# Three dense PSUM banks and five small ones in the last stage of a hybrid decoder layer

## The chip, the cores and the metric

The kernel runs on one core of a Trainium2 chip. The metric is device time in microseconds (us) of one execution; a comparison uses the median of several executions. The engines are TensorE (PE, with its weight loads PEld), VectorE (DVE), ScalarE (ACT), GpSimd (POOL) and SyncE (SP), which here only issues DMAs.

## The reference, cut to what matters

One layer of a decoder is applied to a prompt of 2048 tokens and to 8 sequences of 4 new tokens. After an RMS norm, one projection feeds three mixers side by side; their outputs go through an output projection and are added to the residual; an MLP with a squared ReLU follows.

```python
u = rmsnorm(h, W['norm_mix_g'][l])
proj = u @ W['w_in'][l]                       # 2048+32 tokens, 2824 columns
oa, _ = banded_attention(qa, ka, va, 128, 1, tab_a, sinks)          # mixer A
for window, dil in ((128, 1), (512, 4), (2048, 16)):                 # mixer C
    o, s = dilated_banded_attention(qc, kc, vc, window, dil, tab_c)
y, h_last = ssd_chunked(xs, dt, A, bm, cm, h0)                       # mixer B, chunks of 128
h = h + mixed @ W['w_out'][l]
h = h + square(relu(rmsnorm(h) @ W['w_up'][l])) @ W['w_down'][l]
```

## The kernel before, in words

Four stages run one after another; the change touches only the last, `core` (from about 676 us of the span to its end). Every dense product is taken in three float16 matmuls (high by high, high by low, low by high), so one dense unit of 512 tokens is 24 matmuls into one PSUM bank.

**Order.** A planner writes one list of units, and every engine goes through this list in order, each doing its own part of a unit. The list starts with the convolution and gate columns of the projection (`col`, 12 columns for each of 4 blocks of 512 tokens, each cut into two halves of 12 matmuls), with small units strewn between the halves: attention slots (`att`), the parts of the scan (`scan`), and the joining of the branches (`weigh`, `turn`). Then come, for each of 4 token blocks, `out` (8 units), `sum` (the norm), and four rounds of 8 `up` and 8 `down` units, with the small units of the next block behind each of the first ones. In the fourth round the `down` units alternate with `y` (four transposes that turn a finished part of the result back) and with `out` of the next block: `down, y, out, down, y, out, ...`. In the last block there is no next `out`, and each unit has two pieces of 256 and 288 columns.

**Attention slots.** Slot k works on up to four tiles at once, in this order on PE: values of tile k-3 (O, line 2466: probabilities times values), turning of the probabilities of tile k-2 (P, line 2478), scores of tile k-1 (S, line 2490), turning of queries and keys of tile k (T, line 2501). Three engines drain them: DVE copies O out first (lines 2174 and 2175, which ends with the semaphore `o_ready`), then reduces S (line 2191) and takes the low half of P (line 2210, `lo_ready`); ACT copies the high half of P (line 2024) and T (line 2029, `qk_ready`). A slot behind the second half of a column comes after that column's convolution on DVE (line 2254, three operations, and line 2257), which waits for ACT's two copies of the column (lines 1945 and 1952). A slot behind an `up` unit comes after DVE's two operations for that unit (lines 2147 and 2150).

**Banks.** PSUM has eight banks of 512 float32 columns. Here `dense` has 2, taken in turn by all the dense units and by `y`; `spare` has 6, each given by hand to certain small products. A planner function `claim(key, bank, semaphore, count)` records who used a bank last, and PE, ahead of a product, waits until that last user has been drained (`free`). Before the change `spare[0]` holds T, the turned x of a scan chunk (X) and the chunk's state (H); `spare[1]` and `spare[2]` hold S, with the turned B, the gate sums and C times B (CB), the turned join (J); `spare[3]` and `spare[4]` hold P and the decays; `spare[5]` holds O, the chunk's output Y and the two sums of `dt`.

Of the kernel before, what the change touches and what calls it, by code (L numbers as in the profile page):

```python
# [11 lines left out]
ACT = mybir.ActivationFunctionType  # L12
# [5 lines left out]
P = 128  # L18
# [6 lines left out]
HD = 64  # L25
STATE = 128
HB = 8
# [1255 lines left out]
NB = len(PIECES)  # L1283
BW = 544
HF = 8
NDENSE, NSPARSE = 2, 6


def core(nc, io, before):

    with ExitStack() as ctx:
# [242 lines left out]
        for kind, b, i, k in units:  # L1534
            if kind in ("out", "up", "down") or kind == "col" and k == 0:
                slot_of[kind, b, i] = len(slot_at)
                slot_at.append((kind, b, i))
            if kind == "col" and k == 0:
                bank = counts["dense"] % NDENSE
                bank_of["col", b, i] = dense[bank]  # L1540
                counts["dense"] += 1
                claim(("col", b, i), f"dense{bank}", col_taken, 12 * b + i + 1)
                slot_free.append((col_done, 12 * b + i + 1))
            if kind in ("out", "sum", "up", "down", "y", "tail"):
                for q, _, _ in pieces(b) if kind in ("out", "sum", "up", "down") else [(0, 0, 0)]:
                    order[kind, b, i, q] = counts[kind]
                    bank = counts["dense"] % NDENSE
                    bank_of[kind, b, i, q] = dense[bank]
                    counts[kind] += 1
                    counts["dense"] += 1  # L1550
                    if kind in ("y", "tail"):
                        counts["act" if i % 2 else "dve"] += 1
                        free = (y_act, counts["act"]) if i % 2 else (y_dve, counts["dve"])
                    else:
                        free = ({"out": out_sq, "sum": total_log, "up": r_ready, "down": down_added}[kind], counts[kind])
                    claim((kind, b, i, q), f"dense{bank}", *free)
                if kind in ("out", "up", "down"):
                    slot_free.append(({"out": out_done, "up": up_done, "down": down_done}[kind], counts[kind]))
            elif kind == "dt" and b:
                claim(("dt",), 5, dt_step, 10)  # L1560
            elif kind == "att":
                first, end = b, i
                for key, n in (("O", k - 3), ("P", k - 2), ("S", k - 1)):
                    if first <= n < end and att[n][3]:
                        e = real_no[n] + 1
                        if key == "O":
                            claim(("O", n), 5, o_ready, e)
                        elif key == "P":
                            claim(("P", n, 0), 3, lo_ready, 2 * e - 1)
                            claim(("P", n, 1), 4, lo_ready, 2 * e)  # L1570
                        else:
                            claim(("S", n), 1, top, e)
                            claim(("S", n), 2, top, e)
                if k < end:
                    claim(("T", k), 0, qk_ready, k + 1)
            elif kind == "scan":
                c = b
                if i == 0:
                    claim(("X", c), 0, x_ready, c + 1)
                    claim(("B", c), 1, b_ready, c + 1)  # L1580
                    claim(("CB", c), 2, low_ready, c + 1)
                    claim(("D", c), 3, seg_ready, c + 1)
                    claim(("D", c), 4, seg_ready, c + 1)
                elif i == 1:
                    claim(("Y", c), 5, skipped, c + 1)
                    claim(("H", c), 0, state_ready, c + 1)
                else:
                    claim(("G", c), 1, g_log, c + 1)
            elif kind == "turn":
                claim(("J", b), 2, jl_ready, b + 1)  # L1590
# [56 lines left out]
        with nc.Block() as block:  # L1647
# [276 lines left out]
            def _(act):  # L1924
# [114 lines left out]
                def dt(part):  # L2039
                    if part == 0:  # L2040
                        act.wait_ge(dt_in, 64)
                        act.activation(rate[:, :], rate[:, :], ACT.Exp).then_inc(dt_act, 1)
                        act.wait_ge(dt_step, 3)
                        act.activation(dt_e[:, :, :], dt_e[:, :, :], ACT.Exp, scale=-1.0).then_inc(dt_act, 1)
                        act.wait_ge(dt_step, 4)
                        act.activation(dt_l[:, :, :], dt_y[:, :, :], ACT.Ln).then_inc(dt_act, 1)
                        return
                    act.wait_ge(dt_sum, 1)
                    act.activation(small[:, :, DECAY, :], spare[5][:, 128:256].rearrange("p (c h) -> p c h", h=HB), ACT.Exp).then_inc(dt_act, 1)
                    act.wait_ge(dt_step, 10)  # L2050
                    act.activation(dt_e[:, :, :], dt_e[:, :, :], ACT.Exp).then_inc(dt_act, 1)

# [64 lines left out]
            def _(dve):  # L2117
# [51 lines left out]
                def attention(first, end, k):  # L2169
                    if first <= k - 3 < end and att[k - 3][3]:  # L2170
                        e = real_no[k - 3]
                        dve.wait_ge(o_done, e + 1)
                        got = spare[5][:, 0:4 * (HD + 1)].rearrange("p (h d) -> p h d", d=HD + 1)
                        dve.tensor_copy(o[:, e % RO, 0:256].rearrange("p (h d) -> p h d", d=HD), got[:, :, 0:HD])
                        dve.tensor_copy(o[:, e % RO, 260:264], got[:, :, HD]).then_inc(o_ready, 1)
                    if first <= k - 1 < end and att[k - 1][3]:
# [37 lines left out]
                def dt(part):  # L2214
# [21 lines left out]
                        return  # L2236
                    dve.wait_ge(dt_sum, 1)
                    dve.wait_ge(dt_act, 4)
                    then(dve.tensor_scalar(small[:, :, NACUM, :], spare[5][:, 0:128].rearrange("p (c h) -> p c h", h=HB), -1.0, None, ALU.mult))
                    then(dve.tensor_tensor(dt_e[:, :, :], spare[5][:, 128:256].rearrange("p (c h) -> p c h", h=HB), small[:, :, NACUM, :], ALU.add))  # L2240
                    dve.wait_ge(dt_act, 5)
                    then(dve.tensor_tensor(small[:, :, DT_END, :], dt_e[:, :, :], small[:, :, DT, :], ALU.mult))

# [40 lines left out]
                def scan_2(c):  # L2284
                    dve.wait_ge(yy_done, c + 1)
                    for kk in range(4):
                        last = dve.scalar_tensor_tensor(y[:, kk, :], xbc[:, c % 2, kk, :], d_skip[:, kk:kk + 1], spare[5][:, kk * P:(kk + 1) * P],
                                                        ALU.mult, ALU.add)
                    last.then_inc(skipped, 1)
                    dve.wait_ge(faded, c + 1)  # L2290
                    dve.wait_ge(h_done, c + 1)
                    dve.tensor_tensor(state[:, 1 - c % 2, :], state[:, 1 - c % 2, :], spare[0][:, :], ALU.add).then_inc(state_ready, 1)
# [73 lines left out]
            def _(pe):  # L2366
# [87 lines left out]
                def give_values(n):  # L2454
                    kind, _, _, _, prev = att[n]
                    e = real_no[n]
                    pe.wait_ge(v_ready, n + 1)
                    pe.wait_ge(lo_ready, 2 * e + 2)
                    free(pe, "O", n)
                    halves = (0, 1) if prev else (1,)  # L2460
                    for hh in range(4):
                        kv = place(kind, hh)[3] // HD
                        for half in halves:
                            slot = (n if half else n - 1) % RV
                            for j, (ps, vs) in enumerate(((p_hi, v_hi), (p_hi, v_lo), (p_lo, v_hi))):
                                last = pe.matmul(spare[5][:, hh * (HD + 1):(hh + 1) * (HD + 1)], ps[:, 2 * hh + half, :], vs[:, slot, kv, :],  # L2466
                                                 start=half == halves[0] and j == 0, stop=half == 1 and j == 2)
                    last.then_inc(o_done, 1)

# [44 lines left out]
                def dt(part):  # L2514
# [2 lines left out]
                    pe.wait_ge(dt_in, 64)  # L2517
                    pe.wait_ge(dt_step, 8)
                    free(pe, "dt")
                    pe.matmul(spare[5][:, 0:128], upper[:, :], small[:, :, A_, :], start=True, stop=True)  # L2520
                    pe.matmul(spare[5][:, 128:256], ones[:, 0:P], small[:, :, A_, :], start=True, stop=True).then_inc(dt_sum, 1)

                def scan_1(c):
                    pe.wait_ge(chunk_in[c % 2], 32 * (c // 2 + 1))
# [18 lines left out]
                def scan_2(c):  # L2543
# [6 lines left out]
                    for hh in range(HB):  # L2550
                        rows = slice(HD * (hh % 2), HD * (hh % 2) + HD)
                        cols = slice(hh // 2 * P, (hh // 2 + 1) * P)
                        pe.matmul(spare[5][rows, cols], xdt[:, hh * HD:(hh + 1) * HD], dec[:, hh, :], start=True, stop=False)  # L2553
                        last = pe.matmul(spare[5][rows, cols], state[:, c % 2, hh * HD:(hh + 1) * HD], grown[:, hh, :], start=False, stop=True)
                    last.then_inc(yy_done, 1)
                    pe.wait_ge(b_ready, c + 1)
                    free(pe, "H", c)
# [160 lines left out]
```

## Time and profile before

| | |
|---|---|
| median of 3 executions | 3014.73 us (3011.99 to 3016.62) |
| the profiled execution | 3010.46 us, of which the span is 3008.6 us |
| PE busy | 2596.1 us, 86% of the span |
| DVE, ACT, POOL busy | 39%, 29%, 9% |
| mean granted clock of TensorE | 0.918 |
| chain that ended last | PE 63%, DVE 6%, DMA 3%, ACT 3% |

The span is what the trace covers, and the execution's own time lies a little over it. A share of busy time is a mean over stages with different limits, so the change has to be read in the last stage, by who waits for whom. PE's ends are modelled: consecutive matmuls overlap in the trace, and the distance between the starts tells more than the sum of the durations.

### The profile page before, as it was taken

What the parts mean: (1) busy time and instruction counts of PE and PEld (TensorE: products, weight loads), DVE (VectorE), ACT (ScalarE), POOL (GpSimd) and SP (SyncE); (2) the same over time, 40 slices, a digit from 0 to 9 for tenths busy, and PEclk for the clock granted to TensorE, in tenths of its full rate; (3) what the DMA queues carried; (4) which work ended last, traced back from release to release, by engine and by line L of the source; (5) the groups of instructions that cost most, each with busy time, mean ns of one, the idle gap of its engine ahead of it and who ended that gap; (6) DMA issues with size and microseconds to landing.
All of it is one profiled execution on the core that took longest, in us unless ns stands there. A gap on an engine that the chain in (4) does not pass through costs nothing.

```text
span 3008.6 us, 44189 instructions
## 1 busy us (share of the span) xinstructions
PE 2596.1 (86%) x18107; PEld 1571.7 (52%) x18107; DVE 1163.6 (39%) x2657; ACT 873.1 (29%) x1546; POOL 268.3 (9%) x300
## 2 busy tenths in 40 slices
PE   6899451458999868999898999899899989899999
PEld 3455241454555433655444555444465535678887
DVE  3345223424456614656531544521344432132222
ACT  3232112314565324543321432211333201121111
POOL 0011100001111001211001111000120100100000
PEclk9899755558999989999999999999999999999999
DMA  5354715436555454556674333434333344323232
GB/s 147 130 178 138 72 34 119 117 107 201 186 171 167 152 164 146 186 195 194 206 236 149 111 116 118 124 113 150 106 130 111 98 124 146 110 78 99 92 99 83
DMA packets 340079, 406.39 MB, mean 135 GB/s; under 512 B 79983, under 2 KB 271855, under 8 KB 338096
## 3 DMA queue, kind: packets, MB, share of 16 engines
q1 hardware_dynamic: 339888, 403.70, 43.6%
q8 instruction: 137, 2.24, 0.3%
q14 instruction: 54, 0.44, 0.0%
HBM read 296.40 MB, written 107.23 MB: 134 GB/s over the span
## 4 chain that ended last, share of the span: by engine, by line
PE 63%; DVE 6%; DMA 3%; ACT 3%; issue 2%; SPq 1%; POOL 0%; POOLq 0%; DVEq 0%; ACTq 0%
PE core_dense L2384 53%; PE core_spare L2490 2%; DMA core_js<-scratch_sums 2%; PE core_spare L2478 2%; PE core_spare L2501 1%; PE core_spare L2466 1%; PE core_dense L2409 1%; PE core_spare L2531 1%; DVE core_r L2136 1%; DVE core_col L2254 1%; DVE core_h L2159 1%; DVE core_u L2132 1%; PE core_spare L2553 1%; PE core_spare L2559 0%; PE core_spare L2567 0%
## 5 line engine op out<-in xcount | busy, mean ns | idle before, releaser
L2384 PE MATMUL core_dense<-core_u,core_ring 128*128 128x512 f16 (+2 forms) x4800 | 880.5, 343 | 23.8 <-DVE core_u L2132 23.8
L2384 PEld LDWEIGHTS core_dense<-core_u,core_ring 128*128 128x128 f16 x4800 | 469.5, 99 | 401.6 <-issue 28.0
L2384 PE MATMUL core_dense<-core_r_hi,core_ring 128*128 128x512 f16 (+2 forms) x2560 | 652.8, 341 | 2.5 <-DVE core_h L2159 2.5
L2384 PE MATMUL core_dense<-core_r_lo,core_ring 128*128 128x512 f16 (+2 forms) x1280 | 436.7, 341 | 0.0
L2384 PEld LDWEIGHTS core_dense<-core_r_hi,core_ring 128*128 128x128 f16 x2560 | 251.8, 98 | 200.6 <-issue 10.4
L2384 PE MATMUL core_dense<-core_pu,core_ring 128*128 128x512 f16 x1152 | 268.1, 390 | 24.2 <-DMA core_pu<-scratch_u 17.2
L2159 DVE SCALAR_TENSOR_TENSOR core_h<-core_dense,core_h 128x512 f32<-128x512 f32 (+2 forms) x160 | 94.5, 591 | 494.2 <-PE core_dense L2384 494.1
L2001 ACT ACTIVATE core_r<-core_dense 128x512 f32<-128x512 f32 (+2 forms) x160 | 82.9, 518 | 583.5 <-PE core_dense L2384 583.4
L2147 DVE TENSOR_TENSOR core_r<-core_r 128x512 f32<-128x512 f32 (+2 forms) x160 | 94.7, 592 | 368.7 <-ACT core_r L2001 368.7
L539 PE MATMUL tok_prod<-tok_w_hi,tok_u 128*128 128x512 f16 (+1 forms) x768 | 200.3, 351 | 0.0
L2384 PEld LDWEIGHTS core_dense<-core_pu,core_ring 128*128 128x128 f16 x1152 | 115.3, 101 | 157.9 <-issue 21.6
L2384 PEld LDWEIGHTS core_dense<-core_r_lo,core_ring 128*128 128x128 f16 x1280 | 125.9, 98 | 95.6 <-issue 2.4
L2123 DVE SCALAR_TENSOR_TENSOR core_ring<-core_w_raw,core_ring 128x1024 f16<-128x1024 f32 x72 | 90.6, 1260 | 160.1 <-ACT core_ring L1932 159.1
L539 PE MATMUL tok_prod<-tok_w_lo,tok_u 128*128 128x512 f16 (+1 forms) x384 | 134.5, 350 | 0.0
L2036 ACT ACTIVATE core_p<-core_p,core_neg 128x256 f32<-128x256 f32 (+1 forms) x256 | 99.9, 463 | 81.0 <-DVE core_neg L2198 80.4
L2254 DVE SCALAR_TENSOR_TENSOR core_col<-core_conv_raw,core_cw,core_col 128x512 f32<-128x512 f32 x96 | 73.9, 770 | 96.2 <-ACT core_conv_raw L1952 93.9
L1890 POOL TENSOR_TENSOR core_v_hi<-core_qkv,core_ones 128x256 f16<-128x256 f32 (+1 forms) x82 | 64.4, 786 | 509.4 <-PE core_spare L2466 313.2
L539 PEld LDWEIGHTS tok_prod<-tok_w_hi,tok_u 128*128 128x128 f16 x768 | 75.6, 100 | 61.8 <-issue 3.3
L2150 DVE TENSOR_TENSOR core_r_lo<-core_r,core_r_hi 128x512 f16<-128x512 f32 (+2 forms) x160 | 99.5, 622 | 18.1 <-DVE core_r L2147 1.8
L1911 POOL TENSOR_TENSOR core_ssum<-core_ssum,core_r 128x512 f32<-128x512 f32 (+1 forms) x28 | 35.9, 1284 | 769.9 <-ACT core_r L1981 769.9
L2191 DVE CUSTOM_DVE_ANT_0 core_p<-core_spare,core_bias 128x256 f32<-128x256 f32 (+1 forms) x256 | 81.3, 373 | 42.0 <-PE core_spare L2490 35.4
L1971 ACT ACTIVATE core_h<-core_dense 128x512 f32<-128x512 f32 (+2 forms) x40 | 20.7, 518 | 241.3 <-PE core_dense L2384 241.3
(339 smaller groups left out, 3122.2 us busy)
## 6 DMA issues: line engine op xcount, KB each, us to landing
core_ring<-scratch_kept_w SPq DMA_DIRECT2D x264, 512.0 KB, 3.7
scratch_kept_w<-core_ring SPq DMA_DIRECT2D x72, 512.0 KB, 5.3
core_qkv<-out_tok SPq DMA_DIRECT2D x48, 384.0 KB, 5.0
core_w_raw<-in_w_up SPq DMA_DIRECT2D x32, 512.0 KB, 4.5
core_w_raw<-in_w_down SPq DMA_DIRECT2D x32, 512.0 KB, 4.5
out_tok<-tok_tok SPq DMA_DIRECT2D x16, 644.0 KB, 3.0
smp_kc<-in_c_kt SPq DMA_DIRECT2D x8, 1152.0 KB, 8.0
smp_v<-in_c_v SPq DMA_DIRECT2D x8, 1152.0 KB, 5.0
```

What stands on the lines that cost most here:

```text
L539: last = pe.matmul(bank[0:nt, 0:w], l, r[:, k, c0:c0 + w], start=k == 0 and i == 0, stop=k == KT - 1 and i == 2, skip_group_check=True)
L1890: pool.tensor_tensor(hi, v, ones[:, 0:w].rearrange("p (h d) -> p h d", d=HD), ALU.mult).then_inc(vh_ready, 1)
L2001: act.activation(r[:, n % 2, 0:w], bank_of["up", b, f, q][:, 0:w], ACT.Relu, scale=1.0 / (WS * HS)).then_inc(r_ready, 1)
L2036: last = act.activation(p[:, hh, cols], p[:, hh, cols], ACT.Exp, bias=neg[:, hh:hh + 1])
L2123: dve.scalar_tensor_tensor(ring[:, q % R, :, 1, :], w_raw[:, n % RW, :, :], WS, ring[:, q % R, :, 0, :], ALU.mult, ALU.subtract).then_inc( ...
L2147: dve.tensor_tensor(r2[:, n % 2, 0:w], r[:, n % 2, 0:w], r[:, n % 2, 0:w], ALU.mult).then_inc(r2_ready, 1)
L2150: dve.tensor_tensor(r_lo[:, f % HF, off:off + w], r2[:, n % 2, 0:w], r_hi[:, f % HF, off:off + w], ALU.subtract).then_inc(rl_ready, 1)
L2159: dve.scalar_tensor_tensor(here, bank_of["down", b, i, q][:, 0:w], HS * HS / WS, here, ALU.mult, ALU.add).then_inc(down_added, 1)
L2191: last = dve.tensor_tensor_reduce(p[:, hh, cols], spare[1 + bank][:, :].rearrange("p (a c) -> p a c", c=2 * P)[:, at, cols], bias[:, BIAS_ ...
L2254: dve.scalar_tensor_tensor(dst, conv_raw[:, i, j:j + 512], cw[:, i, j:j + 1], dst, ALU.mult, ALU.add).then_inc(tap, 1)
L2384: ins = pe.matmul(bank, w[:, k, part, :], s, start=first and j == 0, stop=last and j == 2, skip_group_check=True)
L2478: last = pe.transpose(spare[3 + b][:, at:at + P], p[:, 2 * b + hh, half * P:(half + 1) * P], ident[:, :])
```

## The change

The eight banks are split anew: `dense` gets 3 and `spare` 5. What lay in `spare[5]` moves: O and the two sums of `dt` go to `spare[0]`, where T is; Y goes to `spare[2]`, where CB is. No instruction is added or taken away, and the order of the units stays. What changes is which bank a product takes, and so which drain PE waits for ahead of it.

```diff
-NDENSE, NSPARSE = 2, 6
+NDENSE, NSPARSE = 3, 5
...
-                claim(("dt",), 5, dt_step, 10)
+                claim(("dt",), 0, dt_step, 10)
...
-                            claim(("O", n), 5, o_ready, e)
+                            claim(("O", n), 0, o_ready, e)
...
-                    claim(("Y", c), 5, skipped, c + 1)
+                    claim(("Y", c), 2, skipped, c + 1)
```

Every reader and writer of these products is changed with them, from `spare[5]` to `spare[0]` (O on PE and DVE, `dt` on PE, ACT and DVE) or to `spare[2]` (Y on PE and DVE).

## Rows read from the trace of the kernel before

**Rows 1.** The column stage by windows: busy time (x instructions), clock, DMA share, GB/s.
```profile
678.00:1075.00 397.00, 361.92 (x2376) 202.51 (x2376) 208.38 (x675) 193.00 (x354) 55.17 (x70) 0.96 0.54 173
```
**Rows 2.** PE's waits: line, whom it waited for, us in total, times, longest.
```profile
PE core_spare L2574 <- DVE core_jt L2333: 37.2, 16, 4.2
...
PE core_dense L2409 <- DVE core_h L2159: 7.9, 18, 0.4
PE core_spare L2466 <- DVE core_p_lo L2210: 7.7, 3, 2.9
...
PE core_dense L2384 <- DVE core_h L2159: 2.5, 9, 0.4
PE core_dense L2409 <- ACT core_r L1981: 2.1, 3, 0.8
```
**Rows 3.** Timeline of PE, fourth rounds: start, us, line, [idle before, releaser].
```profile
1562.90 0.60 PE L2444 MATMUL core_dense<-core_ident,core_h 128*128 128x128 f32 x4
1563.94 1.13 PE L2409 MATMUL core_dense<-core_ident_w,core_x 128*128 128x128 f32 x8 [0.44 <-DVE core_h L2159]
...
1639.40 0.79 PE L2409 MATMUL core_dense<-core_ident_w,core_x 128*128 128x128 f32 x5 [0.83 <-ACT core_r L1981]
...
2963.72 0.27 PE L2384 MATMUL core_dense<-core_r_hi,core_ring 128*128 128x256 f16 x1 [0.20 <-DVE core_h L2159]
```
**Rows 4.** Timeline of PE and DVE, the first slot with both O and T.
```profile
709.61 0.66 PE L2501 MATMUL core_spare<-core_ident,core_qkv 128*128 128x128 f32 x4
710.11 5.34 PE L2384 MATMUL core_dense<-core_pu,core_ring 128*128 128x512 f16 x24
...
709.54 2.33 DVE L2254 SCALAR_TENSOR_TENSOR core_col<-core_conv_raw,core_cw,core_col 128x512 f32<-128x512 f32 x3 [2.21 <-ACT core_conv_raw L1952]
...
712.32 0.15 DVE L2175 COPY core_o<-core_spare 128x4 f32<-128x4 f32 x1
```
**Rows 5.** The same, the next two slots.
```profile
716.86 0.66 PE L2501 MATMUL core_spare<-core_ident,core_qkv 128*128 128x128 f32 x4
...
722.99 0.19 PE L2466 MATMUL core_spare<-core_v_hi,core_p_hi 128*128 128x65 f16 x1 [2.88 <-DVE core_p_lo L2210]
...
717.94 0.29 DVE L2234 SCALAR_TENSOR_TENSOR core_small<-core_small,core_rate 128x128 f32<-128x128 f32 x1
...
721.04 0.15 DVE L2175 COPY core_o<-core_spare 128x4 f32<-128x4 f32 x1
...
722.14 0.75 DVE L2210 TENSOR_TENSOR core_p_lo<-core_spare,core_p_hi 128x256 f16<-128x256 f32 x2
```
**Rows 6.** The same, a slot behind column 6 and the next O.
```profile
746.80 0.66 PE L2501 MATMUL core_spare<-core_ident,core_qkv 128*128 128x128 f32 x4
...
751.89 0.19 PE L2466 MATMUL core_spare<-core_v_hi,core_p_hi 128*128 128x65 f16 x1 [1.84 <-DVE core_p_lo L2210]
...
749.94 0.15 DVE L2175 COPY core_o<-core_spare 128x4 f32<-128x4 f32 x1
```
**Rows 7.** The same, the last slot of the column stage that has both.
```profile
907.88 0.66 PE L2501 MATMUL core_spare<-core_ident,core_qkv 128*128 128x128 f32 x4
...
910.57 0.15 DVE L2175 COPY core_o<-core_spare 128x4 f32<-128x4 f32 x1
```
**Rows 8.** The same, slots behind `up` units, first block and third.
```profile
1222.32 0.60 PE L2501 MATMUL core_spare<-core_ident,core_qkv 128*128 128x128 f32 x4
...
1223.61 0.14 DVE L2175 COPY core_o<-core_spare 128x4 f32<-128x4 f32 x1
...
2267.74 0.44 PE L2501 MATMUL core_spare<-core_ident,core_qkv 128*128 128x128 f32 x2
...
2268.64 0.15 DVE L2175 COPY core_o<-core_spare 128x4 f32<-128x4 f32 x1
```
**Rows 9.** Windows of PE: busy time (x instructions), granted clock, DMA share, GB/s.
```profile
723.50:726.90 3.40, 3.32 (x18) 0.50 0.70 268
...
751.90:755.30 3.40, 3.32 (x33) 1.00 0.80 294
```

More of the change, by code:

```diff
@@ L2048, in dt @@
                     act.wait_ge(dt_sum, 1)
-                    act.activation(small[:, :, DECAY, :], spare[5][:, 128:256].rearrange("p (c h) -> p c h", h=HB), ACT.Exp).then_inc(dt_act, 1)
+                    act.activation(small[:, :, DECAY, :], spare[0][:, 128:256].rearrange("p (c h) -> p c h", h=HB), ACT.Exp).then_inc(dt_act, 1)
                     act.wait_ge(dt_step, 10)
@@ L2172, in attention @@
                         dve.wait_ge(o_done, e + 1)
-                        got = spare[5][:, 0:4 * (HD + 1)].rearrange("p (h d) -> p h d", d=HD + 1)
+                        got = spare[0][:, 0:4 * (HD + 1)].rearrange("p (h d) -> p h d", d=HD + 1)
                         dve.tensor_copy(o[:, e % RO, 0:256].rearrange("p (h d) -> p h d", d=HD), got[:, :, 0:HD])
@@ L2238, in dt @@
                     dve.wait_ge(dt_act, 4)
-                    then(dve.tensor_scalar(small[:, :, NACUM, :], spare[5][:, 0:128].rearrange("p (c h) -> p c h", h=HB), -1.0, None, ALU.mult))
-                    then(dve.tensor_tensor(dt_e[:, :, :], spare[5][:, 128:256].rearrange("p (c h) -> p c h", h=HB), small[:, :, NACUM, :], ALU.add))
+                    then(dve.tensor_scalar(small[:, :, NACUM, :], spare[0][:, 0:128].rearrange("p (c h) -> p c h", h=HB), -1.0, None, ALU.mult))
+                    then(dve.tensor_tensor(dt_e[:, :, :], spare[0][:, 128:256].rearrange("p (c h) -> p c h", h=HB), small[:, :, NACUM, :], ALU.add))
                     dve.wait_ge(dt_act, 5)
@@ L2286, in scan_2 @@
                     for kk in range(4):
-                        last = dve.scalar_tensor_tensor(y[:, kk, :], xbc[:, c % 2, kk, :], d_skip[:, kk:kk + 1], spare[5][:, kk * P:(kk + 1) * P],
+                        last = dve.scalar_tensor_tensor(y[:, kk, :], xbc[:, c % 2, kk, :], d_skip[:, kk:kk + 1], spare[2][:, kk * P:(kk + 1) * P],
                                                         ALU.mult, ALU.add)
@@ L2465, in give_values @@
                             for j, (ps, vs) in enumerate(((p_hi, v_hi), (p_hi, v_lo), (p_lo, v_hi))):
-                                last = pe.matmul(spare[5][:, hh * (HD + 1):(hh + 1) * (HD + 1)], ps[:, 2 * hh + half, :], vs[:, slot, kv, :],
+                                last = pe.matmul(spare[0][:, hh * (HD + 1):(hh + 1) * (HD + 1)], ps[:, 2 * hh + half, :], vs[:, slot, kv, :],
                                                  start=half == halves[0] and j == 0, stop=half == 1 and j == 2)
@@ L2519, in dt @@
                     free(pe, "dt")
-                    pe.matmul(spare[5][:, 0:128], upper[:, :], small[:, :, A_, :], start=True, stop=True)
-                    pe.matmul(spare[5][:, 128:256], ones[:, 0:P], small[:, :, A_, :], start=True, stop=True).then_inc(dt_sum, 1)
+                    pe.matmul(spare[0][:, 0:128], upper[:, :], small[:, :, A_, :], start=True, stop=True)
+                    pe.matmul(spare[0][:, 128:256], ones[:, 0:P], small[:, :, A_, :], start=True, stop=True).then_inc(dt_sum, 1)
                 def scan_1(c):
@@ L2552, in scan_2 @@
                         cols = slice(hh // 2 * P, (hh // 2 + 1) * P)
-                        pe.matmul(spare[5][rows, cols], xdt[:, hh * HD:(hh + 1) * HD], dec[:, hh, :], start=True, stop=False)
-                        last = pe.matmul(spare[5][rows, cols], state[:, c % 2, hh * HD:(hh + 1) * HD], grown[:, hh, :], start=False, stop=True)
+                        pe.matmul(spare[2][rows, cols], xdt[:, hh * HD:(hh + 1) * HD], dec[:, hh, :], start=True, stop=False)
+                        last = pe.matmul(spare[2][rows, cols], state[:, c % 2, hh * HD:(hh + 1) * HD], grown[:, hh, :], start=False, stop=True)
                     last.then_inc(yy_done, 1)
```

## The prediction

> **What bounds the kernel now.** I read the page's busy shares first: PE is busy for 86% of the span, so a change pays only where PE stands still, and costs wherever it makes PE stand still. The windows confirm it for the column stage, where the attention slots of the first tiles lie: PE is busy for 361.9 of 397 us, DVE for 208.4 [rows 1]. DVE is no bound there on the whole, but it can be late at one point. Second, I read PE's waits. Three groups are waits for a dense bank: `out` behind the drain of `down` (7.9 us, 18 times), matmuls of `down` behind the drain of another `down` (2.5 us, 9 times), and `out` behind ACT's drain of the `out` before it (2.1 us, 3 times) [rows 2]. These 30 waits, 12.5 us of idle time, are all that a third dense bank can remove; no wait of `up` or of `col` for a bank stands in the list. Third, I read the timeline at the places that the moved products touch: for every attention slot, when T starts on PE and when DVE has finished copying out the O of the same slot. Today these are in different banks; after the change T must wait for that copy.
>
> **The gain: three dense banks.** With two banks, the short `y` (four transposes, 0.60 us) is the only thing between a `down` and the `out` that takes its bank [rows 3]. `out` then waits out the rest of DVE's drain, 0.44 us. With three, `out` takes the bank of the product three before it, which lies a whole dense unit back, so the wait goes in all of the 24 places in the first three blocks, and the 6 in the last block with its half-width pieces go as well (0.20 us each [rows 3]). An unwaited successor starts ahead of the modelled end of the last transpose: T starts at 709.61 and lasts 0.66, the dense unit behind it starts at 710.11, 0.16 before that end [rows 4]. So each place is worth its idle time plus 0.16: 12.5 + 30 x 0.16 = 17.3 us. What is late next there? `y` still needs its `down` added, which was so a unit earlier, and the weights and x are asked for several units ahead; I see nothing that takes the place. Bounds: 0 (something else was as late) and 17.3; I take 17.3, since the releaser in each row is a drain.
>
> The Trainium skill (TensorE: Matmul & The Clock Gate, "HAM oscillation") tells of a matmul kernel in which double-buffering PSUM on top gave no further gain. By that the gain would be 0 and the sum +39.7 instead of +22.4. The 30 waits of this trace speak against it here.
>
> **The cost in the column stage.** T of slot k now waits for `o_ready` of the O that stands at the head of the same slot; only P and S lie between. DVE reaches the copy only after its convolution of the column just finished, and that itself starts after ACT's copies. In the first slot with both, T starts at 709.61; the convolution runs from 709.54, and the copy ends at 712.47, 2.86 us after T's start [rows 4]. Of the 22 slots of this stage that have both, eleven have T ahead of the copy's end: by 2.86, 4.33, 0.69, 2.83, 3.29, 0.67 among the first sixteen tiles and 2.52, 1.91, 2.39, 2.83, 2.84 among the next twelve; the first and the last stand in [rows 4] and [rows 7]. Their sum is 27.2 us. To each I add 0.10 for PE to start after the semaphore, as where O waited for the low half of P (which ends at 722.89, O at 722.99 [rows 5]): 28.3 us. PE is in order, so all dense work behind T moves by as much.
>
> Three parts of this come back. At 716.86 DVE was late because the `dt` steps held it until 718.23 [rows 5]; with PE already 2.96 later, its column is later too while `dt` is not. The column behind which it lies ends at 715.45 [rows 4], then at 718.41; with some 1.2 us for ACT's two copies (estimate: DVE's passes of that size take 0.78 each, 2.33 for three [rows 4], and the two overlap) the convolution starts at 719.6 in place of 718.2, 1.4 later. T is ready 2.96 later, so this stall is 1.6 shorter. Next, O at 722.99 had waited 2.88 us for a low half on DVE; PE now comes later by more, so this wait is swallowed whole, with its 0.16: 3.0. Likewise at 751.89, where 1.84 was waited [rows 6]: 2.0. In sum 6.6, which leaves 21.7 us. All else in this stage hangs on PE's own progress (a column ends, then ACT copies, then DVE convolves), so the delay isn't hidden. Bounds: 28.3, nothing back, and 28.3 less all of the 7.7 us of such waits [rows 2] and the 1.6, with as much again where ACT was late: 15.
>
> **The clock.** Behind the idle 2.88 us before 722.99 the granted clock fell to 0.50 (1.2 of 2.4 GHz) from 723.5 to 726.9; behind the 1.84 before 751.89 it stayed at 1.00 [rows 9]. A stretch of 3.4 us at half rate loses 1.7 us of matmuls. Five of the new stalls leave PE idle for about 2.85 to 3.0 us (the slots at 709.61, 716.86, 739.01, 746.80 and 900.23); four more for 1.6 to 2.6. The drop at 723.5 goes with its wait. Bounds: -1.7 (no new drop) and 9 x 1.7 - 1.7 = 13.6. I take four new drops, as these idle times lie right at the one that shows a drop: 4 x 1.7 - 1.7 = 5.1 us.
>
> **The cost in the blocks.** In each of the first three blocks, slots behind `up` have T ahead of the copy's end five times, since DVE's two operations for the `up` unit come first: by 0.14, 0.13, 1.43, 1.04 and 1.04 us. The third of the first block stands at 1222.32 against 1223.75 and the fifth of the last at 2267.74 against 2268.79 [rows 8]. With 0.10 each it is 4.3 us a block, 12.9 us for three. PE waits for nothing else soon after, and no stall is long enough for the clock by [rows 9]. Bounds: 11.3 without the 0.10, and 15 if T's hidden weight load adds 0.14.
>
> **What costs nothing.** Y in CB's bank: Y already waits for the scores that DVE makes after it has read CB, in order on one engine, so the new wait always ends first. CB of the next chunk comes after X, which waits for the state that DVE updates after it has read Y. O behind T: O now waits for ACT's copy of the T of the slot before, and at least half a column lies between. X behind the last O has a whole column between. `dt` keeps its place in front of O. Were that cover gone, each would cost about one copy, 0.5 us [rows 4], some 8 us over 16 chunks.
>
> **The sum.** -17.3 + 21.7 + 5.1 + 12.9 = +22.4 us. Against the profiled execution, 3010.46 us, that is 3033. The median of the runs shown is 4.3 us above that execution, 3014.73, and the runs after will be set beside it: 3037.
>
> **Rivals.**
> - *The stalls are paid back (not slower).* PE waits 37.2 us, 16 times, for the weighing on DVE ahead of the turned joins [rows 2]. If the weighing doesn't move when PE does, a later PE waits less there, and up to 33 of the 34.6 us of stalls vanish. It decides from the point where over 22 us come back; all back, the seams' gain is left with the clock's cost: 3014.7 - 17.3 + 5 + 2 = about 3004. Against it: SP loads the sums for the weighing only after the scan's outputs, and these come from PE in the same order, so both move together.
> - *No gain from the third bank.* The seams are held by the next thing in line. Then +39.7: 3054. The rule above would have it so. For it speaks only that a wait for several semaphores shows its last one; against it, that the last one is the bank's drain in all 30.
> - *The clock falls behind every stall.* Nine drops and nothing paid back: -17.3 + 28.3 + 13.6 + 12.9 = +37.5: 3052. Stalls of 1.6 to 2.6 us lie between the two rows, so it can't be excluded.
> - *The change doesn't do what it says:* no T waits, as the bank's last user is another. But O is claimed in the slot ahead of T, so the wait is there; with the gain alone it would be 2997.
>
> **How the numbers follow.** Forecast (3021 to 3047) 0.70; all drops 0.10; no gain 0.07; paid back 0.10; no waits 0.03. About 6 us, 0.2%, is what a measurement of this kernel can tell from no change. Slower: the first three, 0.87. Of the paid-back case 0.07 falls within 0.2% and 0.03 below it, so the same is 0.07 and faster, with the case of no waits, 0.06. Range: the low end takes in part of the paid-back case, 3013; the high end the two dear cases, 3055.
>
> **What would show it.** Right: no bank wait of lines 2409 and 2384 for the drains of lines 2159 and 1981 in PE's waits; a new one of line 2501 for line 2175, about 26 times, some 30 us; PE's wait of line 2466 for line 2210 down from 7.7 to about 3; more half-clock stretches between 700 and 920. Wrong: T's new waits below 15 us, the column stage less than 10 us longer, or the seams still idle. If the time after is under 3015, the stalls were paid back somewhere that I did not see.

## The result, and the profile after

The changed kernel took 3035.08 us (median of 4 executions, 3030.49 to 3039.32); the kernel before, beside it, 3015.68 us (4 executions, 3011.99 to 3016.99). The ratio is 1.0064, with an interval of 1.0048 to 1.008: it is slower by 19.3 us (14.5 to 24.1). 3037 had been forecast. The profiled execution of after took 3039.32 us and is the longest of its four, while that of before lies under its median, so the two traces stand 28.9 us apart in their spans (3037.5 against 3008.6). Stages read from them hold some 10 us more than the medians do, and are read with that in mind.

The page of after shows the same work, only later:

```profile
span 3037.5 us, 44188 instructions
PE 2600.1 (86%) x18107; PEld 1574.9 (52%) x18107; DVE 1162.3 (38%) x2657; ACT 872.1 (29%) x1546; POOL 266.9 (9%) x300
```

PE's busy time grew by 4 us only; the rest of the added span is idle time of PE. PE's waits (line, whom it waited for, us in total, times, longest) say where it is:

```profile
PE core_spare L2501 <- DVE core_o L2175: 39.3, 26, 3.4
PE core_spare L2574 <- DVE core_jt L2333: 37.8, 16, 4.3
...
PE core_spare L2466 <- DVE core_p_lo L2210: 2.9, 1, 2.9
```

The first row is new: T behind the copying out of O. The second is as in [rows 2]: the weighing moved with PE, and PE waits for it as long as before. The third had 7.7 us and 3 places in [rows 2]. The other three rows of [rows 2], the waits for a dense bank, are gone from the list.

A fourth round, where 24 of the 30 bank waits were, looks so in after (start, us, line):

```profile
1599.60 0.60 PE L2444 MATMUL core_dense<-core_ident,core_h 128*128 128x128 f32 x4
1600.04 1.06 PE L2409 MATMUL core_dense<-core_ident_w,core_x 128*128 128x128 f32 x8
1600.93 5.34 PE L2384 MATMUL core_dense<-core_u,core_ring 128*128 128x512 f16 x24
```

`out` starts 0.44 us after `y` and no longer 1.04 [rows 3], and its group lasts 1.06 us in place of 1.13. The first slot with both O and T went the other way:

```profile
711.25 0.72 PE L2490 MATMUL core_spare<-core_qk_t 64*128 64x128 f32 x8
715.16 0.63 PE L2501 MATMUL core_spare<-core_ident,core_qkv 128*128 128x128 f32 x4 [3.20 <-DVE core_o L2175]
715.63 7.03 PE L2384 MATMUL core_dense<-core_pu,core_ring 128*128 128x512 f16 x24
...
711.82 2.60 DVE L2254 SCALAR_TENSOR_TENSOR core_col<-core_conv_raw,core_cw,core_col 128x512 f32<-128x512 f32 x3 [2.58 <-ACT core_conv_raw L1952]
714.46 0.17 DVE L2257 COPY core_conv_raw<-core_conv_raw 128x3 f32<-128x3 f32 x1
714.53 0.42 DVE L2174 COPY core_o<-core_spare 128x256 f32<-128x256 f32 x1
714.87 0.15 DVE L2175 COPY core_o<-core_spare 128x4 f32<-128x4 f32 x1
```

PE has done S and stands still for 3.20 us, while DVE, in order, works through the convolution of the column before it comes to the two copies, 0.49 us of work, that free the bank. T starts 0.14 us after the second copy ends. The 24 dense matmuls behind it take 7.03 us where they took 5.34 [rows 4], because the clock fell:

```profile
714.90:719.10 4.20, 3.94 (x13) 0.59 0.71 237
725.90:732.70 6.80, 5.20 (x15) 0.50 0.48 157
```

These are windows of PE (length, busy time and instructions, granted clock, DMA share, GB/s) behind the first two stalls. 0.50 is the lower of the two levels, 1.2 GHz. By stage, the traces give these lengths:

| stage | after less before, us | forecast |
|---|---|---|
| column stage | +31.0 | +26.8 |
| first three blocks, slots behind `up` | +4.1, +6.9, +4.1 | +4.3 each |
| fourth rounds of the first three blocks, and the last block's | -5.7, -5.7, -5.3, -2.9 | -17.3 in all |
| all before the column stage | +2.1 | 0 |

The two sides of the sum can be seen in two windows each, first of before, then of after: the column stage from its 700th us on, and the first fourth round.

```profile
699.40:1100.90 401.50, 347.52 (x2312) 0.94 0.52 167
1556.70:1648.30 91.60, 85.12 (x433) 1.00 0.53 171
```
```profile
701.60:1134.10 432.50, 356.86 (x2313) 0.91 0.49 156
1594.00:1679.90 85.90, 83.31 (x433) 1.00 0.57 185
```

In the column stage the window grew by 31.0 us, PE's busy time by only 9.3 of these, and the clock went down; in the fourth round the same 433 instructions take 5.7 us less, at an unchanged full clock.

The Trainium skill (Perfetto Trace Analysis, "Optimizing Tensor Performance", Matmuls) would have independent matmul groups rotate through different PSUM banks, so that the evacuation of one overlaps the matmuls of the next. This trace agrees with it: the dense products were given a third bank for such a rotation, and the first fourth round became 5.7 us shorter; O and T came to share one bank, and PE waits 39.3 us for its drain.

### The profile page after: what moved, and what is told of

It reads as the page before. It is cut to its first block, busy times and chain, and to the rows that moved or that the text cites. A ratio compares the mean times of both kernels' runs of the same rounds, so it can differ in the third digit from the quotient of the medians.

```text
span 3037.5 us, 44188 instructions
## 1 busy us (share of the span) xinstructions
PE 2600.1 (86%) x18107; PEld 1574.9 (52%) x18107; DVE 1162.3 (38%) x2657; ACT 872.1 (29%) x1546; POOL 266.9 (9%) x300
## 4 chain that ended last, share of the span: by engine, by line
PE 64%; DVE 6%; DMA 3%; ACT 2%; issue 2%; SPq 1%; POOL 0%; POOLq 0%; DVEq 0%; ACTq 0%
PE core_dense L2384 53%; PE core_spare L2490 2%; DMA core_js<-scratch_sums 2%; PE core_spare L2501 1%; PE core_spare L2478 1%; DVE core_col L2254 1%; PE core_spare L2466 1%; PE core_dense L2409 1%; PE core_spare L2531 1%; DVE core_r L2136 1%; DVE core_u L2132 1%; PE core_spare L2553 0%; PE core_spare L2559 0%; PE core_spare L2567 0%; PE core_dense L2444 0%
## 5 line engine op out<-in xcount | busy, mean ns | idle before, releaser
L2384 PE MATMUL core_dense<-core_pu,core_ring 128*128 128x512 f16 x1152 | 278.3, 401 | 24.4 <-DMA core_pu<-scratch_u 17.6
L2501 PE MATMUL core_spare<-core_ident,core_qkv 128*128 128x128 f32 x273 | 48.4, 294 | 50.2 <-DVE core_o L2175 39.3
```

What stands on the lines that cost most here:

```text
L2384: ins = pe.matmul(bank, w[:, k, part, :], s, start=first and j == 0, stop=last and j == 2, skip_group_check=True)
L2501: last = pe.transpose(spare[0][:, q * P:(q + 1) * P], qkv[:, n % RQ, q * P:(q + 1) * P], ident[:, :])
```

## The experiments

Eight kernels ran, each beside the kernel before on the same chip. They split the change into its edits, and then test what could be had without its cost. A difference in us is the ratio less 1, times the median of the kernel before. The ratio is taken over all the executions, so it can lie a few us off the distance of the two medians (38.3 against 41.8 us in experiment 1).

**1. The cost alone.** The changed kernel with its dense banks back at two; O and `dt` stay in T's bank, Y in CB's.

```diff
-NDENSE, NSPARSE = 3, 5
+NDENSE, NSPARSE = 2, 6
```

> The new places of O, Y and the sums of dt, but two dense banks as before; one bank stays empty. Theory (the sum of the prediction): all of the cost and none of the gain, +39.7 us over the kernel before, 3055 us, with PE's 30 waits for a dense bank (12.5 us) back in the list and T's 26 waits for the copy of O (39.3 us in the changed kernel's trace) still there. Rival (the third bank gained nothing, so the measured +19 is all that the waits of T cost): about the time of the changed kernel, +19 us, 3035 us.

Measured: 3055.82 us against 3013.99, ratio 1.0127 (1.011 to 1.0144), +38.3 us. Its waits hold both lists, T's new row and the dense bank's three old ones:

```profile
PE core_spare L2501 <- DVE core_o L2175: 39.6, 26, 3.4
...
PE core_dense L2409 <- DVE core_h L2159: 7.9, 18, 0.4
```

So the banks of the slots cost 38.3 us (33 to 43), and the third dense bank gives some 19 of them back. The rival, that 19 us are all of the cost, has fallen.

**2. The gain alone.** The kernel before, in which only the dense units of the fourth rounds (and `y`) take turns over three banks, the third being `spare[5]`, which the small products leave free there.

```diff
+if kind in ("y", "tail") or kind == "out" and b or kind == "sum" and b or kind == "down" and i >= 3 * KT:
+    turn_no = counts["fourth"] % 3
+    counts["fourth"] += 1
+    bank_of[kind, b, i, q], bank = ((dense[0], "dense0"), (dense[1], "dense1"), (spare[5], 5))[turn_no]
```

> The kernel before, in which the bank of O and Y serves as a third dense bank only in the fourth rounds (down, y, out, sum, tail), where no attention slot and no scan runs; O, Y and dt stay where they were. Theory: the gain alone, 30 waits gone, -17.3 us, 2998 us. Rival (what waited for the bank has something else as late behind it): no change, 3015 us.

Measured: 3002.08 us against 3013.99, ratio 0.9954 (0.9941 to 0.9968), -13.9 us (-17.8 to -9.6). No wait for a dense bank is left, and `out` lies behind `y` as in after:

```profile
1570.60 0.60 PE L2449 MATMUL core_dense<-core_ident,core_h 128*128 128x128 f32 x4
1571.04 1.06 PE L2414 MATMUL core_spare<-core_ident_w,core_x 128*128 128x128 f32 x8
```

The rival of no gain has fallen. In the trace its fourth rounds are 19.6 us shorter, to the tenth as in after, and 7.6 us are added in the other blocks and 4 before and in the column stage, where nothing was changed. The interval holds 17.3 and does not reach 19.6. The Trainium skill (TensorE: Matmul & The Clock Gate, "HAM oscillation") reports that PSUM double-buffering gave its kernel no further gain; here a third buffer gave 13.9 us, and the measurement decides.

**3 and 4. The cost by halves.** The kernel before, with O in T's bank only for tiles 0 to 27 (the column stage), and only from tile 28 on (the blocks).

```diff
-claim(("O", n), 5, o_ready, e)
+claim(("O", n), 0 if n < 28 else 5, o_ready, e)     # 3; in 4: n >= 28
```

> The kernel before, with O of the first 28 tiles (those of the column stage) in the bank of T and all other O in its own bank; two dense banks. Theory: the column stage's part of the cost alone, +21.7 of stalls and +5.1 by the clock, 3041 us, all of it between 700 and 930 us of the span, with 11 waits of T for the copy of O, some 25 us. Rival (the cost is a small one in each of the 52 slots that have O and T): 22 of 52 of the +38.3 measured with both, 3030 us, and more than 11 waits.

Measured: 3038.88 us against 3013.21, ratio 1.0091 (1.0077 to 1.0105), +27.4 us (23 to 32).

> The counterpart: O of the first 28 tiles in its own bank, all other O in the bank of T; two dense banks. Theory: 3 x 4.3 = +12.9 us, 3027 us, 15 waits of T for the copy of O, some 14 us, no new half-clock stretch. Rival (as for the other run): 30 of 52 of 38.3, +22 us, 3036 us.

Measured: 3028.52 us, ratio 1.0047 (1.0034 to 1.0061), +14.2 us (10 to 18). T's wait splits as the prediction had it; the first row is that of 3, the second that of 4:

```profile
PE core_spare L2501 <- DVE core_o L2175: 26.9, 11, 3.4
```
```profile
PE core_spare L2501 <- DVE core_o L2175: 12.2, 15, 1.4
```

Eleven places and fifteen, each at its time: in sum 41.6 us, within the interval of the 38.3 that both cost together. The rival, a small cost in each of the 52 slots, has fallen by the number of the waits; its times, +16 and +22 us, lie outside both intervals too.

**5. Y and `dt` alone.** The kernel before with Y in `spare[2]` and `dt` in `spare[0]`, O left where it was.

```diff
-claim(("dt",), 5, dt_step, 10)
+claim(("dt",), 0, dt_step, 10)
...
-claim(("Y", c), 5, skipped, c + 1)
+claim(("Y", c), 2, skipped, c + 1)
```

> The kernel before with only Y moved to the bank of C times B and the sums of dt to the bank of T; O keeps its own bank and there are two dense banks. Theory: the new waits always end before others that PE has there anyway, so no change, 3015 us and no new wait in PE's list. Rival (Y's drain ahead of the next C times B, or dt's ahead of the next T, holds PE): 0.5 us in 16 chunks, up to +8 us, 3023 us.

Measured: 3012.69 us, ratio 0.9997 (0.9988 to 1.0006), -0.9 us (-3.6 to 1.8), and no new row among the waits. These two moves cost nothing that can be told, and the rival of up to 8 us has fallen.

**6. The stalls filled.** Experiment 1 with 24 transposes of the identity into the now empty `spare[5]`, whose results nobody reads, ahead of T in nine slots of the column stage. They keep PE at work while DVE gets to the copy, so they tell what the idle time itself costs from what the clock costs behind it.

```diff
+if k in (3, 4, 7, 8, 19, 20, 21, 26, 27) and first < 28:
+    for n in range(24):
+        pe.transpose(spare[5][:, n % 4 * P:(n % 4 + 1) * P], ident[:, :], ident[:, :])
```

> The run with the cost alone (O, Y and dt in their new places, two dense banks), but in the nine longest-waiting slots of the column stage PE turns the identity 24 times into the empty bank (2.6 us of work whose result nobody reads) ahead of its wait for the copy of O. Theory of the clock: the stalls stay as long, but PE is no longer idle in them, so the half-clock stretches behind them go, and the column stage is some 6 us shorter than in that run (13.6 us less at half clock), 3049 us. Rival (the drops have nothing to do with the stalls, or PE's idle time costs nothing beyond itself): the time stays at 3056 us, or gets longer by the part of the 2.6 us that sticks out of the shorter stalls, up to +3.

Measured: 3047.87 us against 3013.21, ratio 1.0113 (1.0098 to 1.0129), +34.1 us. The transposes fill the first stall nearly to its end, and PE's wait for O's copy falls from 39.6 to 15.4 us:

```profile
710.54 2.84 PE L2513 MATMUL core_spare<-core_ident 128*128 128x128 f32 x24
713.54 0.63 PE L2501 MATMUL core_spare<-core_ident,core_qkv 128*128 128x128 f32 x4 [0.16 <-DVE core_o L2175]
```

The same window of experiment 1 and of this one:

```profile
701.00:930.00 229.00, 196.86 (x1393) 0.93 0.47 160
```
```profile
701.00:930.00 229.00, 217.64 (x1652) 0.97 0.48 161
```

The granted clock rose from 0.93 to 0.97. Over the whole column stage half clock lasts 47 us in place of 63, none of the six new stretches that experiment 1 has behind its stalls is left, and the stage takes 422.8 us in place of 428.1. So the traces show that the idle time of the stalls brings the half clock. What that costs the times do not settle: they fell by 4.2 us against experiment 1, but the two intervals overlap.

**7. The copy first.** The changed kernel, in which DVE copies O out ahead of the convolution (or of its two operations for an `up` unit), not behind it. Nothing else is touched; T still waits for the copy, in the same bank.

```diff
+if kind == "up" or kind == "col" and k and i < KT:
+    ahead = next_att(at)          # the slot that follows this unit, if one does
+    if ahead is not None:
+        drain_o(*ahead[1:])       # lines 2174 and 2175
+        early_o.add(ahead)
+if kind == "att" and (kind, b, i, k) not in early_o:
+    drain_o(b, i, k)
```

> The changed kernel, but DVE copies O out before the convolution of the column, or before its two operations for an up unit, and not behind them. Theory (T waits only because the copy is queued behind this work on DVE): T's waits fall from 39.3 us to below 5, their clock drops go with them, and the gain is left: 2998 us, 0.5% faster than the kernel before. Rival (O and T in one bank cost by themselves, the drain of O being too long for the time that P and S take, or the delayed convolution comes back as a wait elsewhere): at least 10 us of the waits stay, or new ones of PE for DVE in lines 2466 and 2384 take their place, 3010 us or more.

Measured: 2994.45 us against 3013.99, ratio 0.9937 (0.9923 to 0.995): 19.0 us faster than the kernel before (15 to 23). The wait has shrunk to three places, and in the first slot the copy ends at 711.47, before PE asks for it:

```profile
PE core_spare L2519 <- DVE core_o L2175: 3.1, 3, 1.6
```
```profile
711.34 0.71 PE L2508 MATMUL core_spare<-core_qk_t 64*128 64x128 f32 x8
711.99 0.66 PE L2519 MATMUL core_spare<-core_ident,core_qkv 128*128 128x128 f32 x4
...
710.98 0.42 DVE L2174 COPY core_o<-core_spare 128x256 f32<-128x256 f32 x1 [1.54 <-PE core_spare L2484]
711.32 0.15 DVE L2175 COPY core_o<-core_spare 128x4 f32<-128x4 f32 x1
711.92 2.33 DVE L2256 SCALAR_TENSOR_TENSOR core_col<-core_conv_raw,core_cw,core_col 128x512 f32<-128x512 f32 x3 [0.44 <-ACT core_conv_raw L1952]
```

DVE was idle when O was ready; the copies lie in that gap, and the convolution still waits for ACT after them.

**8. The copy first, in the kernel before.** The same order of DVE with the banks of before.

> The kernel before, with only the order of DVE changed: O is copied out before the convolution or the up unit's operations. O has its own bank, there are two dense banks. Theory: nobody waits for that copy here, so it moves only O's three waits for the low half of P (7.7 us): between 0 and -4 us, 3010 to 3014 us. Rival (the order on DVE was worth more by itself, and explains why the changed kernel with that order gained 19.5 us where the third bank alone gained 13.9): -5 us or more, 3009 us or less.

Measured: 3013.36 us, ratio 1.0001 (0.9992 to 1.001). Where O has a bank of its own, the order of the copy is worth nothing, and the rival, a gain of 5 us or more, has fallen. O's three waits for the low half of P, which the expectation would have moved, stay: PE stands still ahead of O three times for 6.9 us in all, after 7.7 us [rows 2]. So the 19.0 us of experiment 7 come from the third dense bank, whose price the order takes away. Experiments 2 and 7 have the same gain in the fourth rounds of their traces (19.6 us), and their intervals overlap; whether the 5 us between their gains, 13.9 and 19.0, mean anything stays open.

## Why the prediction was right, and where its steps were off

- **The seams, -17.3.** Right in place: all 30 waits for a dense bank are gone, and nothing took their place. The size was a little off: the four stretches are 19.6 us shorter in three traces. The term that was missing is in the group of `out`: behind a wait it lasts 1.13 us [rows 3], without one 1.06, so each of the 21 `out` is worth 0.07 us more than its idle time and the 0.16 of the earlier start; that is 1.5 of the 2.3 us. By time, experiment 2 gives 13.9 (9.6 to 17.8).
- **Column stage, stalls of 21.7 and clock of 5.1.** The sum was right: 26.8 forecast, 27.4 measured alone. The split was a little off. In the traces half clock lasts about 50 us in the stage before, 74 in after, 68 in experiment 3 and 63 in experiment 1 (added up over narrow windows), so 13 to 24 us were added where the forecast had 10. It costs only where PE works in it, which is 25, 45, 41 and 37 us. Half of what was added there, 6 to 10 us, is lost where 5.1 stood, and that leaves about 21 of the 27 to 31 us for the stalls. The step that missed is the number and length of the new drops: four of 3.4 us had been chosen between none and nine; there are seven in after and six in each of experiments 1 and 3, and three of these nineteen last 6.8. The length of a stall does not sort them as [rows 9] suggested: in experiment 1 a stall of 2.60 us has a drop behind it and one of 2.92 us has none. (The prediction's count of the stalls near 3 us was also one short by its own list, as the last slot has 2.84, and its lower bound of 15 does not come out of the terms named for it: 28.3 less 7.7 and 1.6 is 19.0.) The stalls' own step held: T's eleven waits, 28.3 less the 1.6 of the slot behind `dt`, make 26.7, and 26.9 is in the trace. The two waits of O that were to be swallowed were: line 2466 went from 7.7 to 2.9 us.
- **Blocks, 12.9.** Measured alone 14.2 (10 to 18), and 15.1 in the trace of after. The wake-up was taken as 0.10 us; T starts 0.14 to 0.15 after the copy's end. The rows below are T of the second and the third slot of the first block, and the end of the copy ahead of the third: the copy ends at 1257.39, T starts at 1257.54. With 15 places that is 0.7 us more. By block the forecast was 4.3 each, and the first and the third took 4.1, but the second 6.9 (7.9 and 8.2 in the traces of experiments 1 and 4). Half clock lasts 3.4 us more in the second block of after, which costs up to 1.7; the rest stays open.

```profile
1248.91 0.41 PE L2501 MATMUL core_spare<-core_ident,core_qkv 128*128 128x128 f32 x2 [0.21 <-DVE core_o L2175]
1257.54 0.63 PE L2501 MATMUL core_spare<-core_ident,core_qkv 128*128 128x128 f32 x4 [1.40 <-DVE core_o L2175]
...
1257.25 0.14 DVE L2175 COPY core_o<-core_spare 128x4 f32<-128x4 f32 x1
```

- **Y and `dt`, nothing.** Right, by experiment 5.
- **The sum, +22.4.** 19.3 was measured, with 22.4 inside its interval (14.5 to 24.1). By parts run alone it is 27.4 + 14.2 - 0.9 - 13.9 = 26.8, somewhat more. The intervals of the parts are some 4 us each way, so parts and whole don't contradict each other, and a term of a few us could not be told from them. Terms were off both ways (more half clock and longer blocks, a larger gain at the seams), so that the sum came within 3 us is in part luck.
- **The signs named.** The bank waits went, T's wait came 26 times, more half clock lies in the column stage. Its size, "some 30 us", was wrong in the text: the prediction's own terms, 26.7 + 12.9, make 39.6, and 39.3 was measured.
- **The rivals.** *Paid back* fell: the wait for the weighing is 37.8 us after 37.2, so it moved with PE, as had been argued; that its loads are the reason was not tried. *No gain from the third bank* fell by experiment 2. *No T waits* fell by the trace. *All drops* (nine, with nothing paid back) is out by the time, +37.5 against at most 24.1, though more half clock came than the four drops stood for.

What the prediction did not ask is whether the late copy had to be late. It took DVE's order as given and priced the wait; experiment 7 changes that order and turns the loss of 19.3 into a gain of 19.0.

## What to carry to other kernels

Before two products share a PSUM bank, look at when the drain of the first ends against the start of the second, slot by slot, and read what stands ahead of that drain on its in-order engine: here 0.49 us of copying stood behind 2.3 us of convolution. If the drain can go ahead of that work, the bank is free to share, and the one that it frees can go to products that wait for each other. Price a wait as its idle time and the late start of the matmuls behind it, and allow for the clock when many of the stalls are long.

## What the runs showed of the hardware

- `out`'s eight small f32 products take longer behind a wait: 1.13 us against 1.06 without one, and the dense unit behind them starts 0.96 us after them against 0.89. T's four do not show this: 0.63 us behind a wait, 0.66 without [rows 4].
- The clock of the column stage is no fixed cost. Stalls that are alike leave it at half for 63 us in one trace (experiment 1) and for 74 in another (after). With transposes on PE in the nine longest of them it is 47 us (experiment 6).
- DVE's passes are slower in places: the three of the first convolution take 2.60 us in after and 2.33 in before and in experiment 7 [rows 4]. No run was made for the cause.
